# A two-block transformer kernel: attention, an output projection and its hand-over to the feed-forward worked one token tile at a time, and two last products moved to ScalarE

### What does this kernel compute?

```python
def rms_norm(x, g):
    xf = x.astype(jnp.float32)
    y = xf * lax.rsqrt(jnp.mean(xf * xf, axis=-1, keepdims=True) + EPS)
    return y.astype(x.dtype) * g

def softmax_attend(q, k, v, scale):
    s = jnp.einsum('bkgqd,bktd->bkgqt', q, k).astype(jnp.float32) * scale
    p = jax.nn.softmax(s, axis=-1).astype(v.dtype)
    return jnp.einsum('bkgqt,bktd->bkgqd', p, v)
...
        h = rms_norm(x, g_attn[l]) * (1.0 + sc_a) + sh_a
        hc = rms_norm(xc, g_attn[l]) * (1.0 + csc_a) + csh_a
        o_l, o_c = hybrid_mixer(h, hc, w_in[l], w_out[l], ...)
        x = x + gt_a * o_l
        h = rms_norm(x, g_ffn[l]) * (1.0 + sc_f) + sh_f
        x = x + gt_f * swiglu(h, ffn_wg[l], ffn_wu[l], ffn_wd[l])
...
        x = x + jnp.square(jax.nn.relu(hm @ w_up)) @ w_down
    return rms_norm_2(x, norm_final_g)
```

### What was edited?

In the first attention, row maxima are negated as they are reduced, the scale is applied to the queries as they are copied, and the maximum, the exponential and the division each signal for one token tile (in "diff" steps the division still waits for both). The addition of the mask to the bias on GpSimd is cut into four. The two split halves of two weight units are made in steps of their own. In the fourth chunk of the output projection the last two weight units are multiplied for token tile 0 first and then for tile 1, and so are the first two units of the first feed-forward product; the residual, the squares, the reciprocal root, the modulation and the transposes between them follow tile by tile. At the end, tile 1 of the first two chunks of the final product is multiplied by the gain on GpSimd ahead of time and by the reciprocal root on ScalarE, and the stores are reordered.

```diff
@@ -307,7 +307,8 @@
             return row.to_broadcast([P, n])
 
         STEPS, STEPS2 = head_steps(), head_steps_2()
-        OUT_SPLIT = {3: 0, 5: 1, len(STEPS) + 1: 2, len(STEPS) + 2: 3}
+        OUT_SPLIT = {2: (0, (0,)), 3: (0, (1,)), 4: (1, (0,)), 5: (1, (1,)),
+                     len(STEPS) + 1: (2, (0, 1)), len(STEPS) + 2: (3, (0, 1))}
 
 
         def front_read(sp, n):
...
@@ -342,21 +343,21 @@
 
             eng.wait_ge(sem("unit_used"), units * 2)
 
-        def hi(act, u4, q, k=KQ, w=NCH, slot=None, before=None, follow=0):
+        def hi(act, u4, q, k=KQ, w=NCH, slot=None, before=None, follow=0, halves=(0, 1)):
 
 
             slot = q % 2 if slot is None else slot
             act.wait_ge(sem(f"landed{q}"), 16 * u4 + (16 * N_LOAD_1 + 16))
...
@@ -385,6 +386,25 @@
 
 
 
+        def pair_by_tokens(pe, u4, q0, outs, X, ks, first, last, done=None, between={}):
+
+            for tk in range(2):
+                c = slice(tk * P, tk * P + P)
+                for i in range(2):
+                    q = q0 + i
+                    for j in range(KQ):
+                        if tk == 0 and j % 2 == 0:
+                            pe.wait_ge(sem("lo_made"), 8 * u4 + 2 * q + 1 + j // 2)
+                        m = mm3(pe, outs[tk][:, :], X[0][:, ks[i] + j, c], X[1][:, ks[i] + j, c],
+                                whi[:, q % 2, j, :], wlo[:, q % 2, j, :],
+                                first and i == 0 and j == 0, last and i == 1 and j == KQ - 1)
+                        if tk == 1 and j % 2 == 1:
+                            m.then_inc(sem("unit_used"), 1)
+                    if (tk, i) in between:
+                        between[tk, i]()
+                if tk == 0 and done:
+                    m.then_inc(sem(done), 1)
+
         def early_hi(act, k):
 
...
@@ -485,25 +505,35 @@
                 pe.wait_ge(sem(T + "_lo"), 2 * q + 2)
...
-            turn_dve(dve, T, 2)
-            lo(dve, U // 4, 2)
-            turn_dve(dve, T, 3)
-            lo(dve, U // 4, 3)
+        H2_ORDER = ((0, 0), (1, 0), (0, 1), (1, 1), (2, 0), (2, 1), (3, 0), (3, 1))
+
+        def h2_bank(n):
+
+            g, i = H2_ORDER[n]
+            return ps[2 * g + i]
+
+        def h2_turn_pe(pe, n):
+
...
@@ -630,7 +660,7 @@
                 m.then_inc(sem("att_scores"), 1)
             s = valued(n - 2)
             if s:
-                pe.wait_ge(sem("att_probs"), n - 1)
+                pe.wait_ge(sem("att_probs"), 2 * n - 3)
...
@@ -654,6 +684,7 @@
                 m.then_inc(sem("att_out"), 1)
             s = valued(n - 2)
             if s:
+                pe.wait_ge(sem("att_probs"), 2 * n - 2)
                 pe.wait_ge(sem("att_pt_copied_a"), s["d"] + 1)
                 att1_turn_probs(pe, n - 2, 1)
 
...
@@ -686,10 +717,11 @@
                 if s["a"] >= 2:
                     act.wait_ge(sem("att_scores"), last_of_turn(s["a"] - 2) + 1)
                 r = s["a"] % 2
+                scale = srcs_of(s)["scale"]
                 act.activation(kT[:, r, :], ps[0][:, :], ACT.Copy)
-                m = act.activation(qT[:, r, 0:SEQ], ps[1][:, 0:SEQ], ACT.Copy)
+                m = act.activation(qT[:, r, 0:SEQ], ps[1][:, 0:SEQ], ACT.Copy, scale=scale)
                 if s["kind"] == "mla":
-                    m = act.activation(qT[0:64, r, 256:512], ps[1][0:64, 256:512], ACT.Copy)
+                    m = act.activation(qT[0:64, r, 256:512], ps[1][0:64, 256:512], ACT.Copy, scale=scale)
                 m.then_inc(sem("att_qk_copied"), 1)
             if turned:
...
@@ -705,33 +737,37 @@
                 par = (n - 1) % 2
                 wait(act, "att_probs_turned", 2 * values_to(n - 2))
                 if n >= 2 and STEPS[n - 2]["half"] == 1:
-                    act.wait_ge(sem("att_probs"), n - 1)
-                act.wait_ge(sem("att_negmax"), n)
+                    act.wait_ge(sem("att_probs"), 2 * n - 2)
                 for i in range(2):
                     na = s["kind"] == "na"
-                    m = act.activation(probs[:, par, i, :], probs[:, par, i, :] if na else s_bank(n - 1, i)[:, :], ACT.Exp,
-                                       bias=stat(NM + 2 * par + i), scale=1.0 if na else srcs_of(s)["scale"],
-                                       accum_out=stat(SUM + 2 * par + i))
-                m.then_inc(sem("att_exp_done"), 1)
+                    act.wait_ge(sem("att_negmax"), 2 * n - 1 + i)
+                    act.activation(probs[:, par, i, :], probs[:, par, i, :] if na else s_bank(n - 1, i)[:, :], ACT.Exp,
+                                   bias=stat(NM + 2 * par + i), scale=1.0,
+                                   accum_out=stat(SUM + 2 * par + i)).then_inc(sem("att_exp_done"), 1)
 
         def att1_dve(dve, n):
 
             s = step(n - 2)
             if s:
                 par = (n - 2) % 2
-                dve.wait_ge(sem("att_exp_done"), n - 1)
-                dve.reciprocal(stat(RIN + 2 * par, 2), stat(SUM + 2 * par, 2))
-                dve.drain()
-                if s["half"] == 1:
-                    dve.tensor_scalar(stat(RIN + 2 * par, 2), stat(RIN + 2 * par, 2), stat(LAM), None, ALU.mult)
+                if s["kind"] == "diff":
+                    dve.wait_ge(sem("att_exp_done"), 2 * n - 2)
+                    dve.reciprocal(stat(RIN + 2 * par, 2), stat(SUM + 2 * par, 2))
                     dve.drain()
+                    if s["half"] == 1:
+                        dve.tensor_scalar(stat(RIN + 2 * par, 2), stat(RIN + 2 * par, 2), stat(LAM), None, ALU.mult)
+                        dve.drain()
                 for i in range(2):
                     p = probs[:, par, i, :]
+                    if s["kind"] != "diff":
+                        dve.wait_ge(sem("att_exp_done"), 2 * n - 3 + i)
+                        dve.reciprocal(stat(RIN + 2 * par + i), stat(SUM + 2 * par + i))
+                        dve.drain()
                     if s["half"] == 1:
                         m = dve.scalar_tensor_tensor(p, p, stat(RIN + 2 * par + i), probs[:, 1 - par, i, :], ALU.mult, ALU.add)
                     else:
                         m = dve.tensor_scalar(p, p, stat(RIN + 2 * par + i), None, ALU.mult)
-                m.then_inc(sem("att_probs"), 1)
+                    m.then_inc(sem("att_probs"), 1)
             s = valued(n - 4)
             if s and s["kind"] == "diff":
                 dve.wait_ge(sem("diff_rstd"), s["head"] + 1)
...
@@ -753,21 +789,16 @@
                 if s["kind"] == "na":
                     wait(dve, "att_probs_turned", 2 * values_to(n - 2))
                     if STEPS[n - 2]["half"] == 1:
-                        dve.wait_ge(sem("att_probs"), n - 1)
-                    if s["head"] == 0:
-                        dve.wait_ge(sem("na_bias_made"), 1)
+                        dve.wait_ge(sem("att_probs"), 2 * n - 2)
+                    dve.wait_ge(sem("na_bias_made"), s["head"] + 1)
                     for i in range(2):
                         p, bank = probs[:, par, i, :], s_bank(n - 1, i)
-                        dve.scalar_tensor_tensor(p[:, 0:256], bank[:, 0:256], src["scale"], nabias[:, s["head"], i, :],
-                                                 ALU.mult, ALU.add)
-                        dve.tensor_scalar(p[:, 256:512], bank[:, 256:512], src["scale"], None, ALU.mult)
+                        dve.tensor_tensor(p[:, 0:256], bank[:, 0:256], nabias[:, s["head"], i, :], ALU.add)
+                        dve.tensor_copy(p[:, 256:512], bank[:, 256:512])
                     dve.drain()
                 for i in range(2):
                     x = probs[:, par, i, :] if s["kind"] == "na" else s_bank(n - 1, i)[:, :]
-                    dve.tensor_reduce(stat(MX + 2 * par + i), x, AX.X, ALU.max)
-                dve.drain()
-                dve.tensor_scalar(stat(NM + 2 * par, 2), stat(MX + 2 * par, 2),
-                                  -1.0 if s["kind"] == "na" else -src["scale"], None, ALU.mult).then_inc(sem("att_negmax"), 1)
+                    dve.tensor_reduce(stat(NM + 2 * par + i), x, AX.X, ALU.max, negate=True).then_inc(sem("att_negmax"), 1)
             s = valued(n - 2)
             if s:
                 dve.wait_ge(sem("att_probs_turned"), 2 * s["d"] + 2)
...
@@ -1182,25 +1213,25 @@
                 if c == 0 and U == U_OUT:
                     na_bias_loads(sp)
 
-        def out_pe(pe, T, U, X, order, turn=lambda c: None):
+        def out_pe(pe, T, U, X, order, turn=lambda c: None, by_tokens=False):
             for c in range(1, 4):
                 wait(pe, T, c - 1)
                 for q in range(4):
+                    if by_tokens and c == 3 and q == 2:
+                        pair_by_tokens(pe, U // 4 + 3, 2, ps[2:4], X, (4 * order[2], 4 * order[3]), False, True, "x1_tokens")
+                        break
                     unit(pe, U // 4 + c, q, ps[2 * (c % 2):2 * (c % 2) + 2], X, 4 * order[q], q == 0, q == 3)
...
@@ -1315,11 +1340,13 @@
                 merge(n)
```

(209 more changed lines are left out.)

4 lines of the change are left out of this document (added).

### What did one profiled run look like?

How to read it: one execution, slowest core, us unless ns; L and a number is a source line. 1 busy time by engine, 2 the same in 40 slices (tenths; PEclk the granted TensorE clock), 3 DMA queues, 4 the chain that set the end, 5 groups by cost and what they waited for, 6 DMA issues and landing times.

```text
span 2851.1 us, 33223 instructions
## 1 busy us (share of the span) xinstructions
PE 2762.6 (97%) x12531; PEld 2227.1 (78%) x12531; DVE 1765.6 (62%) x1962; ACT 1162.6 (41%) x1506; POOL 383.5 (13%) x292
## 2 busy tenths in 40 slices
PE   4999999899999999999999999999999999999998
PEld 1587787577888788888878888888888888888887
DVE  2389974666888755555574556554565656556566
ACT  3132224544444344444454444444444444444443
POOL 2214404000777300000040000000000000000000
PEclk9999999899999999999999999999999999999999
DMA  9988973135877565555555553655556556555563
GB/s 353 334 287 291 322 258 119 45 148 192 278 261 257 196 199 191 178 195 190 188 192 192 170 169 109 217 192 192 185 178 213 180 191 190 190 191 184 191 191 126
DMA packets 286236, 579.02 MB, mean 203 GB/s; under 512 B 14098, under 2 KB 18626, under 8 KB 283966
## 3 DMA queue, kind: packets, MB, share of 16 engines
q1 hardware_dynamic: 277240, 542.55, 57.2%
q0 software_dynamic: 7040, 34.29, 3.5%
q10 hardware_dynamic: 1862, 0.92, 0.1%
HBM read 572.59 MB, written 5.14 MB: 203 GB/s over the span
## 4 chain that ended last, share of the span: by engine, by line
PE 79%; DVE 8%; issue 7%; DMA 3%; DVEq 1%; ACT 1%; POOL 1%; POOLq 1%; SPq 0%; ACTq 0%
PE bank L366 25%; PE bank L368 25%; PE bank L367 25%; DVE w_lo L362 3%; DVE proj_x L1589 1%; DMA w_raw<-in_w_ada 1%; DVE proj_ctx L1589 1%; DMA b_rows<-in_b_ada 1%; DVEq L1588 1%; PE bank L936 1%; PE bank L1928 1%; DMA w_raw<-in_w_in 1%; PE bank L459 1%; PE bank L788 0%; PE bank L825 0%
## 5 line engine op out<-in xcount | busy, mean ns | idle before, releaser
L362 DVE TENSOR_TENSOR w_lo<-w_raw,w_hi 128x1024 fp32r<-128x1024 f32 (+2 forms) x856 | 1132.1, 1347 | 548.6 <-ACT w_hi L354 547.0
L354 ACT ACTIVATE w_hi<-w_raw 128x1024 fp32r<-128x1024 f32 (+2 forms) x856 | 890.3, 1054 | 1179.3 <-PE bank L368 1020.9
L366 PE MATMUL bank<-w_hi,xa_hi 128*128 128x512 f32 (+1 forms) x2304 | 906.9, 394 | 10.4 <-DVE w_lo L362 7.3
L368 PE MATMUL bank<-w_hi,xa_lo 128*128 128x512 f32 (+1 forms) x2304 | 896.2, 389 | 0.0
L367 PE MATMUL bank<-w_lo,xa_hi 128*128 128x512 f32 (+1 forms) x2304 | 895.5, 389 | 0.0
L366 PEld LDWEIGHTS bank<-w_hi,xa_hi 128*128 128x128 f32 x2304 | 433.6, 188 | 111.4 <-DVE w_lo L362 10.7
L368 PEld LDWEIGHTS bank<-w_hi,xa_lo 128*128 128x128 f32 x2304 | 433.2, 188 | 90.3
L367 PEld LDWEIGHTS bank<-w_lo,xa_hi 128*128 128x128 f32 x2304 | 433.8, 188 | 87.3 <-issue 0.7
L366 PE MATMUL bank<-w_hi,ffn_act_hi 128*128 128x512 f32 x800 | 311.6, 390 | 0.2 <-DVE w_lo L362 0.2
L368 PE MATMUL bank<-w_hi,ffn_act_lo 128*128 128x512 f32 x800 | 311.2, 389 | 0.0
L367 PE MATMUL bank<-w_lo,ffn_act_hi 128*128 128x512 f32 x800 | 311.2, 389 | 0.0
(11 more groups left out here) (304 smaller groups left out, 1970.6 us busy)
## 6 DMA issues: line engine op xcount, KB each, us to landing
w_raw<-in_w_in SPq DMA_DIRECT2D x116, 1024.0 KB, 5.1
w_raw<-in_w_ada SPq DMA_DIRECT2D x80, 1024.0 KB, 6.3
w_raw<-in_w_up SPq DMA_DIRECT2D x64, 1024.0 KB, 5.6
w_raw<-in_w_down SPq DMA_DIRECT2D x64, 1024.0 KB, 5.1
w_raw<-in_ffn_wg SPq DMA_DIRECT2D x44, 1024.0 KB, 5.1
w_raw<-in_ffn_wu SPq DMA_DIRECT2D x44, 1024.0 KB, 5.2
w_raw<-in_ffn_wd SPq DMA_DIRECT2D x44, 1024.0 KB, 5.1
w_raw<-in_w_out SPq DMA_DIRECT2D x32, 1024.0 KB, 5.1
```

What stands on the lines that cost most here:

```text
L354: act.activation(whi[:, slot, ks, 0:w], raw[:, q, ks, 0:w], ACT.Copy)\
L362: dve.tensor_tensor(wlo[:, slot, ks, 0:w], raw[:, q, ks, 0:w], whi[:, slot, ks, 0:w].bitcast(F32), ALU.subtract).then_inc(sem("lo_made"), 1)
L366: pe.matmul(out, xh, wh, start=first, stop=False)
L368: return pe.matmul(out, xl, wh, start=False, stop=last)
```

### How fast was the old version?

| what | value |
|---|---|
| median of 3 runs | 2857.41 us (2857.23 to 2862.14) |
| profiled execution | 2852.84 us, span 2851.1 us |
| PE busy | 2762.6 us (97%) |
| DVE busy | 1765.6 us (62%) |
| ACT busy | 1162.6 us (41%) |
| POOL busy | 383.5 us (13%) |
| mean granted TensorE clock | 0.991 of full speed |

### What was expected?

TensorE was taken to set the pace almost everywhere, with a VectorE and ScalarE cycle in the neighbourhood-bias attention steps. Savings of 11 + 5.5 + 1 = 17.5 us from 2857.4 gave 2840 us, range 2829 to 2850 us.

### What happened to the run time?

The edit hardly moved the run time (-0.41%).

The median is 2842.32 us (2840.86 to 2847.40, 5 runs) against 2857.41 us before, 15.1 us less; the ratio of the runs is 0.9959, 95% interval 0.994 to 0.9978.

A forecast was written before the change was run, and what follows sets the result against it.

The forecast's parts named there:

- The attention: 0.55 us a step, 11 us in all.: First attention: exponential starts one reduction earlier, small scaling gone, second reciprocals added; net 0.55 us over 20 steps, about 11 us.
- The hand-over to the feed-forward: 10.5 us of waiting cut to 5, 5.5 us saved.: Output projection to feed-forward: TensorE's 6.8 plus 3.7 us of waiting falls to 5 us with tokens in turn, saving 5.5 us.
- The end: two of seven products off VectorE, 1 us saved.: Kernel end: seven products take 4.72 us on VectorE; two leave it, stores issue one after another, saving 1 us.
- The rival named in the prediction: TensorE already limits most attention steps; reciprocals, signals and the hand-over's VectorE queue add about 6 us: 2863 us; slower 0.05.

### Why was the prediction right in its total and wrong in its parts?

The cause of the measured outcome is the attention, which became 15.95 us shorter (116.49 to 100.54 us in the traces). With the attention part of the change alone the kernel took 2839.66 us, where the whole change took 2842.32 and the kernel before 2857.4. The other parts added nothing that the total shows. The forecast of 2840 us, 2829 to 2850, held, but two of its three terms were far too large, one was too small, and a loss that it did not name took part of the gain back. That the 17.5 us forecast came so near the 15.1 us measured is in good part luck, since these errors cancel.

- *The attention: 0.55 us a step, 11 us in all.* The mechanism was right in the steps that it was read from, those with the neighbourhood bias, and the size was too small. Such a step went from 6.03 to 4.97 us, since the first exponential starts after the first row maximum and VectorE's wait of 1.02 us for the second is gone. With the waits for both tiles put back, and the rest of the attention part kept, this step took 5.78 us and the attention 110.6 us. So the signals for each tile gave 0.81 us of the step and 10 us of the stage; the rest of the part gave 5.9 us (less work on VectorE, the mask in four parts and the split halves in steps of their own, which no run tells apart). What the sum left out is the clock. TensorE's idle time in the stage fell by only 7.2 us (14.25 to 7.06); its busy time for the same 442 matmul records fell by 8.8 us (102.24 to 93.48), with the mean granted clock up from 0.91 to 0.98 (102.24 x 0.91 is 93.0, 93.48 x 0.98 is 91.6, so the work at full clock is nearly the same). So more than half of this gain is paid in matmuls that run faster, not in waits that end sooner.

  Most of the lost clock lies in one stretch of the kernel before. VectorE split both halves of a weight unit in a row (2.36 us) ahead of the low part that TensorE needed next. TensorE stood still for 2.70 us until 518.08 us, its longest wait of the stage, and from 519 to 536 us the granted clock was 0.51, almost the whole stretch at 1.2 GHz. A line of DVE, a line of PE and three windows of the kernel before:

```profile
514.21 2.36 DVE L362 TENSOR_TENSOR w_lo<-w_raw,w_hi 128x1024 fp32r<-128x1024 f32 x2 [0.66 <-ACT w_hi L354]
```

```profile
518.08 2.59 PE L653 MATMUL bank<-probs_T,mla_kv 128*128 128x256 f32 x8 [2.70 <-DVE xa_lo L747]
```

```profile
485.77:519.00 33.23, 29.45 (x120) 16.34 (x119) 21.62 (x43) 17.76 (x41) 0.00 (x0) 1.00 0.00 1
519.00:536.00 17.00, 16.31 (x44) 9.48 (x42) 7.49 (x20) 6.12 (x17) 0.00 (x0) 0.51 0.48 108
536.00:602.26 66.26, 56.47 (x280) 38.14 (x281) 48.60 (x113) 33.72 (x97) 10.44 (x11) 0.97 0.14 53
```

  At full clock these 16.31 us of matmuls would take about 8.3 us (an estimate, 16.31 x 0.51), so this stretch holds some 8 us of the 8.8. The three attention steps across it took 20.9 us (517.85 to 538.78 us, from one row maximum to another), and after the change 13.4 us (521.74 to 535.13 us), nearly half of the stage's gain. There each half is split in a step of its own, no wait of TensorE in the stage is longer than 0.8 us, and the clock is 1.00 from 518.77 us on. That the one stop brought the clock down was not tried by itself. Two further kernels with the same attention code and the same waits of TensorE, one without GpSimd's gate sums and one with its gate loads issued earlier, had a clock of 1.00 in the stage, which took 98.84 us; so 1.7 us of it varies with the clock alone.

- *The hand-over to the feed-forward: 10.5 us of waiting cut to 5, 5.5 us saved.* This step failed by a misread row. The 10.5 us were 6.8 us of waiting for the modulated tile and 3.7 us of waiting behind a split. Both rows named the same line, because a helper makes all the transposes; but the 3.7 us stand at 1450 us, at a transpose of the second block. TensorE idled 6.81 us in the hand-over, and after the change 5.06 us in one trace and 6.3 to 6.4 us in three others. From the last projection matmul to the end of the first gate product it took 34.1 to 34.9 us in the four traces without the by-tile hand-over and 33.5 to 35.1 us in the four with it. The hand-over part alone took 2858.89 us, ratio 1.0007 (0.9988 to 1.0025). The 5 us of remaining waits were estimated well; what they were subtracted from was not there.

- *The end: two of seven products off VectorE, 1 us saved.* VectorE's group did shrink, from seven products in 4.72 us to five in 3.39 us. Yet the time from the last residual addition to the end is 9.45 to 9.50 us in the three traces of kernels with this part and 9.41 to 9.76 us in the five without it. Nothing was gained. The same three traces took 1465.5 us for the long stretch before it, the other five 1464.5 to 1464.6 us: some 0.9 us were lost. Around the new GpSimd product near the end two splits of weights take 3.45 us together in each of the three, where they take 2.35 us in the other five, and TensorE then waits 0.7 us for a low part, a wait that the other five do not have. That is most of the 0.9 us. DVE, POOL and PE timeline of the changed kernel:

```profile
2826.79 3.45 DVE L363 TENSOR_TENSOR w_lo<-w_raw,w_hi 128x1024 fp32r<-128x1024 f32 x2
...
2826.95 2.21 POOL L2471 TENSOR_TENSOR y_sum<-x_res,g_row 128x512 f32<-128x512 f32 x1 [1.99 <-DVE x_res L2003]
...
2830.39 0.47 PE L367 MATMUL bank<-w_hi,ffn_end_hi 128*128 128x512 f32 x1 [0.67 <-DVE w_lo L363]
```

- *What was not in the sum: the first feed-forward became 8.2 us longer* (647.11 to 655.29 us in the traces), 6.1 us of it TensorE's waits for low parts of weights (3.7 to 9.8 us), the rest longer busy time (643.36 to 645.45 us). GpSimd sums the feed-forward's gate row beside it. With these sums and their loads left out of the changed kernel the stage took 640.97 us, TensorE never waited, and the split of half a weight unit took 1.22 us instead of 2.39 us (means from 740 to 880 us). It is the products rather than their loads that do this: in the changed kernel single splits that no product overlaps, at 720.06, 722.15 and 765.67 us, took 1.23 us each, the last with the DMA moving 286 GB/s. The slow splits and the waits exist in the kernel before too (2.35 us from 740 to 880 us); what the hand-over by tiles changes is the timing. GpSimd starts its first product 8.9 us into the stage, where it began 0.7 us ahead of it. With the attention part alone, and GpSimd merely held until it started 6.7 us into the stage, the stage took 653.30 us instead of 645.71 us. In all seven traces with the sums, starts near zero go with 645.7 to 648.8 us, and starts at 6.7 to 9.0 us with 650.9 to 655.3 us. An attempt to start GpSimd earlier in the changed kernel left its first product at 7.1 us, since the loads, issued some 10 us earlier against the stage, landed only 1.7 us earlier; the stage stayed at 655.1 us. The way back is thus not shown, nor whether the hand-over's own order of work adds to the loss. Why a later start meets the splits at worse times stays open. So does how much of the 2.7 us by which the whole change is slower than its attention part is real: their intervals, 0.9940 to 0.9978 and 0.9921 to 0.9954, overlap.

The Trainium skill, page "SBUF — State Buffer", section "SBUF: two separate sides", says that VectorE and GpSimd share a port pair as an exclusive lock held for a whole instruction, and that a VectorE operation with two inputs in SBUF meets it against a GpSimd operation that reads SBUF. By that rule a split (two inputs in SBUF) beside the gate products waits for them; this case's traces agree, with 2.39 us against 1.22 us.

- *The rival named in the prediction* (TensorE is already the limit of the attention, and the added signals cost 6 us, 2863 us) fell in the attention: TensorE idled 14.25 us there, and the stage became shorter with the twelve second reciprocals in it. An added cost did come, but from GpSimd's timing in the feed-forward.

### What carries over to other kernels?

Where two engines hand pairs of tiles to each other, signal each tile by itself; and count the matmuls around the removed waits, because their clock may rise as well. Before a wait goes into a sum, ask for it in the window of its stage: a helper's line collects waits from the whole kernel. When a change shifts the start of a background engine, look at the stage after it, since its collisions with a critical engine move too.

### What was not expected of the hardware?

In the attention, with waits of at most 2.7 us each halved in total, the mean granted clock went from 0.91 to 0.98, and that was worth more (8.8 us of busy time) than the removed waiting (7.2 us). Most of what the clock had cost was one stretch of 17 us at 0.51, behind one stop of 2.70 us. GpSimd's products beside VectorE's splits nearly doubled the splits' mean, from 1.22 to 2.39 us: from 740 to 880 us of the changed kernel VectorE counts 121.7 us as busy and GpSimd 107.6 us, where VectorE counts 75.5 us in the kernel without these products.
